# Unused bytes ahead of the turned activations, in the input projection and in the experts

## Chip, cores and metric

The kernel runs on one core of one Trainium2 chip. The metric is the device time of one execution in microseconds (us); the median of three executions is 2196.8 us (2196.66 to 2198.32).

## What is computed

One decoder layer over 2048 prompt rows and 8 rows of decoding, all in 32-bit floats, width 1024:

```
h    = rmsnorm(x, g_n1) * (1 + sc1) + sh1
proj = h @ w_in                      # 1024 x 2560: q | k | v | value | gate
q, k, v -> dilated window attention; value * sigmoid(gate) -> causal conv -> layernorm -> silu
x    = x + gt1 * (concat(att, conv) @ w_out)
h2   = rmsnorm(x, g_n2) * (1 + sc2) + sh2
x    = x + gt2 * sum over the 2 chosen of 32 experts: (silu(h2 @ w1) * (h2 @ w3)) @ w2
y    = rmsnorm(x, g_final)
```

## The kernel before

The kernel goes through its stages one after the other, each in a block of its own: setup and input projection (`setup_and_projection`), attention over the prompt, the mixers of the decoding rows, output projection and routing, the experts (`experts`), and the combination with the last norm (`combine_and_normalise`).

The large products are made exact enough by splitting each operand in an upper part (rounded to fp32r) and a lower part (the rest). Each product is then three: upper rows by upper weights, lower rows by upper weights, upper rows by lower weights. In every such matmul the rows, turned so that the channels lie on the partitions, are the stationary operand: 128x128 elements, 512 bytes in each partition. The weights are the moving operand: 512 columns, 2048 bytes in each partition.

**Input projection** (16 tiles of 128 rows). TensorE turns the rows (L740), ScalarE writes the upper part `HTH` (L503), VectorE the lower part `HTL` (L615). `project` (L765 to 783) then makes 5 chunks of 512 columns, each of three groups of 8 matmuls: `HTH` by `WIN_H` (L772), `HTL` by `WIN_H` (L776), `HTH` by `WIN_L` (L782). Beside it VectorE does the convolution of the tile before, 31 taps (L640), and ScalarE takes the chunks out of PSUM.

**Experts.** 40 blocks of 128 rows pass through the 32 experts, the ones with few rows through a small path (`small`, `on_groups`, L2609, plain fp32, with `XS` and `GTS` stationary and the raw weights `WIDE` and `W2E` moving). For each block `block_` (L2665 to 2700) does nine groups of 8 matmuls: `XH` by `HI0`, `XL` by `HI0`, `XH` by `LO0`, then the same with `HI1` and `LO1` (L2595), then `GH` by `HI2`, `GL` by `HI2`, `GH` by `LO2` (L2600). Between the sixth and the seventh it turns the next block's rows `XG` (L2584), which GpSimd has gathered by an indirect DMA (L2387), and the gated rows `GE5` (L2590). ScalarE and VectorE split the next expert's weights in halves (L2447, L2525) as these land. The order on each engine is written out by hand; semaphores tie the engines together.

**Output projection** (L2190) is built in the same way: groups of `MT_H` by `WO_H`, `MT_L` by `WO_H`, `MT_H` by `WO_L`. The change doesn't touch it. The **combination** (L2813) has plain fp32 matmuls of 512 columns, `SHARE` stationary and the gathered rows `Y` moving.

**Where the tiles lie.** A stage's tiles lie one behind the other in each partition, in the order in which they are declared, each length rounded up to 32 bytes; what a stage declared is given back at its end. So the place of a tile, counted within 512 bytes, follows from the lengths ahead of it. "Distance" below is the place of the stationary tile less that of the moving one, within 512 bytes; since all steps between the 128x128 pieces and between the 512-column pieces are multiples of 512 bytes, one distance holds for a whole pair of tiles.

```
stage              stationary (place)                  moving (place)              distance
input projection   HTH (320), HTL (320)                WIN_H, WIN_L (320)          0
experts            XH, XL, GH, GL (256)                HI0-2, LO0-2 (256)          0
output projection  MT_H, MT_L (448)                    WO_H, WO_L (64)             384
experts, small     XS (256); GTS (256)                 WIDE (320); W2E (64)        448; 192
combination        SHARE6 (320)                        Y16, Y26 (224)              96
```

Of the kernel before, what the change touches and what calls it, by code (L numbers as in the profile page):

```python
# [9 lines left out]
F32R = mybir.dt.float32r  # L10
# [7 lines left out]
P = 128  # L18
SEQ = 2048
DEC = 8  # L20
D = 1024
KD = D // P
# [14 lines left out]
DEXP = 512  # L37
KF = DEXP // P
# [81 lines left out]
def decoder_step(nc, t, const_at, stop_after=99):  # L120

    with ExitStack() as whole:
# [71 lines left out]
        if stop_after >= 5:  # L194
            for name, shape in (("gate6", [P, 2, D]), ("gf6", [P, D])):
                state[name] = persistent(name, shape)
            state["mods6_in"] = lasting("mods6_in")
            state["down"] = persistent("W2E", [P, KF, D])
            state["x6_in"] = [lasting(f"x6_early_in{n}") for n in range(3)]
            state["dest"] = persistent("dest", [P, ALLT, 2], U32)  # L200
            experts(nc, t, scratch, const, state)
# [35 lines left out]
def setup_and_projection(nc, t, dr, const, K, const_at, state):  # L237
# [7 lines left out]
    with ExitStack() as ctx:  # L245
        def sb(name, shape, dt=F32):
            return ctx.enter_context(nc.sbuf_tensor(name, shape, dt))
# [5 lines left out]

        WH, WL = (sb(x, [P, CHUNKS, KD, 512], F32R) for x in ("WIN_H", "WIN_L"))
        X, H, GS, SIG = state["mod_sb"][:].rearrange("p n c -> p (n c)"), sb("H", [P, D]), sb("GS", [P, 2 * D]), sb("SIG", [P, DCONV])
        HTH, HTL = (sb(x, [P, KD, P], F32R) for x in ("HTH", "HTL"))
        ARENA, TAPW, RB = state["arena"], state["tapw"], sb("RB", [P, HEADS])
        STATS = sb("STATS", [P, 8])
        SSQ, MS, RSTD, SSQD, MSD, RSTDD = (STATS[:, n:n + 1] for n in range(6))
# [1995 lines left out]
def experts(nc, t, dr, const, state):  # L2255
# [7 lines left out]
    with ExitStack() as ctx:  # L2263
        def sb(name, shape, dt=F32):
            return ctx.enter_context(nc.sbuf_tensor(name, shape, dt))
# [6 lines left out]
        W1, W3 = (state["wide"][:].rearrange("p (n k f) -> p n k f", n=2, f=DEXP)[:, n] for n in range(2))  # L2272
        IDX, W2 = sb("IDX", [P, 1], I32), state["down"]
        fetching, turning, ended = sem("fetching"), sem("turning"), sem("rows_ended")
        XG, XH, XL = sb("XG", [P, D]), sb("XH", [P, KD, P], F32R), sb("XL", [P, KD, P], F32R)
        S, G, GH, GL, Y = sb("SE", [P, DEXP]), sb("GE5", [P, DEXP]), sb("GH", [P, KF, P], F32R), sb("GL", [P, KF, P], F32R), sb("YE", [P, D])
        XGS, XS = sb("XGS", [T, D]), sb("XS", [P, KD, T])
        SS, GS, GTS, YS = sb("SS5", [P, P]), sb("GS5", [P, P]), sb("GTS", [P, KF, T]), sb("YS", [P, D // 4])
        HI = [sb(f"HI{n}", [P, KD * DEXP], F32R) for n in range(3)]
# [631 lines left out]
```

## Time and profile before

| | |
|---|---|
| median of three executions | 2196.8 us |
| span of the profiled execution, first to last instruction | 2190.1 us |
| the profiled execution's own time | not given beside its span |
| TensorE matmul busy | 1981.6 us, 90% of the span |
| VectorE / ScalarE / GpSimd busy | 1579.9 / 1050.8 / 539.2 us |
| mean granted TensorE clock | 0.964 of full speed |
| input projection, matmuls of 512 columns | 1920 |
| experts, matmuls of 512 columns | 2880 |
| output projection, matmuls of 512 columns | 816 |

The span is 6.7 us shorter than the median of the executions, which is what lies around it. Matmuls overlap in the profile: each is shown for longer than the time from its start to the next one's start. What a stream of them costs is read from the starts.

### The profile page before, as it was taken

Reading aid. Unit: us, or ns where it says so; the run is one execution under the profiler, and the core shown is the slowest. Engines: PE = TensorE matmul, PEld = TensorE weight load, DVE = VectorE, ACT = ScalarE, POOL = GpSimd, SP = SyncE. Lnnn points to the kernel's source line nnn. Section 1 sums busy time; section 2 is a strip of 40 time slices with the busy share of each in tenths; the row PEclk is TensorE's granted clock in tenths of the full one; section 3 lists DMA queues with packets and bytes.
Section 4 is the critical chain, followed back from the end, with each engine's and each line's share of the span. In section 5 each row is a group of like instructions: output and inputs, shape, how many; then the busy total and the mean of one; then the engine's idle time right before and its main releaser. Section 6 shows DMA issues by size and latency. Waiting matters only on the chain. (4 is left out here: it accounts for less than half of the span.)

```text
span 2190.1 us, 40417 instructions
## 1 busy us (share of the span) xinstructions
PE 1981.6 (90%) x13272; PEld 1589.3 (73%) x13273; DVE 1579.9 (72%) x3133; ACT 1050.8 (48%) x2040; POOL 539.2 (25%) x571
## 2 busy tenths in 40 slices
PE   6999999998999988689999399999899998999976
PEld 3788888886787776378888378788677876778732
DVE  3558889886988888389998568664447674648757
ACT  2312111111888887144453267555436564547623
POOL 1013454430111144015655301000110111010155
PEclk8999999999999999789999599999999999999989
DMA  8686555565668577767777289975758797769968
GB/s 258 235 286 240 198 189 194 202 226 179 214 177 274 177 265 259 235 215 244 263 258 249 76 304 395 349 287 177 250 200 294 280 345 273 267 242 383 394 235 314
DMA packets 221316, 553.21 MB, mean 253 GB/s; under 512 B 28803, under 2 KB 43483, under 8 KB 219930
## 3 DMA queue, kind: packets, MB, share of 16 engines
q1 hardware_dynamic: 170891, 425.60, 55.8%
q0 software_dynamic: 25088, 75.71, 9.7%
q10 hardware_dynamic: 25239, 50.67, 6.7%
q8 instruction: 52, 0.85, 0.2%
q14 instruction: 46, 0.37, 0.1%
HBM read 456.95 MB, written 167.56 MB: 285 GB/s over the span
## 5 line engine op out<-in xcount | busy, mean ns | idle before, releaser
L2525 DVE TENSOR_TENSOR LO<-WIDE,HI 128x2048 fp32r<-128x2048 f32 x128 | 287.0, 2284 | 85.6 <-ACT HI L2447 85.6
L640 DVE SCALAR_TENSOR_TENSOR arena<-arena,tapw 128x512 f32<-128x512 f32 (+3 forms) x435 | 266.4, 692 | 0.0
L2447 ACT CAST HI<-WIDE 128x2048 fp32r<-128x2048 f32 x128 | 238.9, 1909 | 31.0 <-PEq L217 16.2
L445 POOL TENSOR_TENSOR STATS<-STATS,K 128x1 f32<-128x1 f32 x16 | 136.0, 8500 | 311.7 <-ACT H L497 311.7
L2525 DVE TENSOR_TENSOR LO<-W2E,HI 128x2048 fp32r<-128x2048 f32 x64 | 143.8, 2289 | 92.2 <-ACT HI L2447 91.5
L772 PE MATMUL PJ<-WIN_H,HTH 128*128 128x512 f32 x640 | 160.5, 393 | 10.0 <-ACT HTH L503 10.0
L782 PE MATMUL PJ<-WIN_L,HTH 128*128 128x512 f32 x640 | 158.7, 390 | 0.0
L776 PE MATMUL PJ<-WIN_H,HTL 128*128 128x512 f32 x640 | 158.1, 389 | 0.0
L2447 ACT CAST HI<-W2E 128x2048 fp32r<-128x2048 f32 x64 | 118.8, 1905 | 58.8 <-issue 38.4
L772 PEld LDWEIGHTS PJ<-WIN_H,HTH 128*128 128x128 f32 x640 | 118.6, 188 | 38.4 <-ACT HTH L503 13.5
L527 ACT ACTIVATE arena<-PJ 128x512 f32<-128x512 f32 x48 | 28.6, 602 | 231.5 <-PE PJ L782 231.5
L782 PEld LDWEIGHTS PJ<-WIN_L,HTH 128*128 128x128 f32 x640 | 119.8, 188 | 25.5 <-issue 0.8
L776 PEld LDWEIGHTS PJ<-WIN_H,HTL 128*128 128x128 f32 x640 | 120.1, 188 | 24.9
L2387 POOL DMA_INDIRECT XG<-h_rows,IDX x41 | 49.3, 1202 | 323.5 <-PE XP L2584 245.4
L2600 PE MATMUL YP<-HI,GH 128*128 128x512 f32 x320 | 86.4, 414 | 4.9 <-ACT GH L2485 0.7
L2391 POOL DMA_DIRECT2D IDX<-slot_tokens x40 | 23.2, 579 | 274.0 <-issue 266.9
L1275 PE MATMUL TB<-K,PR 128*128 128x128 f32 x600 | 80.9, 278 | 9.5 <-ACT PTS L1157 8.1
L2485 ACT CAST GH<-GP 128x256 fp32r<-128x256 f32 x80 | 29.7, 372 | 120.5 <-PE GP L2590 118.2
L2595 PE MATMUL AE<-HI,XH 128*128 128x512 f32 x320 | 80.3, 393 | 7.7 <-issue 7.7
L1170 ACT ACTIVATE PR<-MOD_,NM 128x256 f32<-128x256 f32 (+1 forms) x192 | 86.5, 460 | 1.3 <-PE TB L1275 0.8
L1170 ACT ACTIVATE PR<-SBX,NM 128x256 f32<-128x256 f32 (+1 forms) x192 | 85.7, 451 | 0.0
L2813 PE MATMUL SUM<-Y,SHARE 128*128 128x512 f32 (+1 forms) x136 | 65.3, 628 | 20.2 <-DMA Y<-expert_rows,dest 20.2
(367 smaller groups left out, 4512.1 us busy)
## 6 DMA issues: line engine op xcount, KB each, us to landing
WIDE<-in_w_expert_gate SPq DMA_DIRECT2D x64, 1024.0 KB, 8.8
WIDE<-in_w_expert_up SPq DMA_DIRECT2D x64, 1024.0 KB
W2E<-in_w_expert_down SPq DMA_DIRECT2D x64, 1024.0 KB
expert_rows<-YE ACTq DMA_DIRECT2D x40, 512.0 KB
expert_rows<-NOROWS POOLq DMA_DIRECT2D x11, 1536.0 KB, 11.7
QN<-q_rows SPq DMA_DIRECT2D x48, 256.0 KB
KN<-out_new_k_prompt SPq DMA_DIRECT2D x48, 256.0 KB, 4.6
VN<-out_new_v_prompt SPq DMA_DIRECT2D x48, 256.0 KB, 4.0
```

The costliest lines, as they stand in the source:

```text
L445: pool.tensor_tensor(MS[:], SSQ[:], const("eps"), ALU.add).then_inc(ms_ready, 1)
L640: ins = nc.vector.scalar_tensor_tensor(out=out, in0=src, scalar=tap, in1=out, op0=ALU.mult, op1=ALU.add)
L772: nc.tensor.matmul(PJ[:, n], HTH[:, k], WH[:, n, k], start=k == 0, stop=False)
L776: nc.tensor.matmul(PJ[:, n], HTL[:, k], WH[:, n, k], start=False, stop=False)
L782: mm = nc.tensor.matmul(PJ[:, n], HTH[:, k], WL[:, n, k], start=False, stop=k == KD - 1)
L1170: ins = nc.scalar.activation(PR[hh][:, h, 0:w], SBX[hh][:, h, 0:w], ACT.Exp, bias=NM[:, head:head + 1], scale=1.0, accum_out=ML[g.q][:, HE ...
L1275: mm = nc.tensor.transpose(TB[u % 2][:, n], PR[head // HH][:, head % HH, k * P:(k + 1) * P], const("ident"))
L2447: nc.scalar.copy(HI[n][:, cols], raw[n][:, cols]).then_inc(hi_ready[n], 1)
L2525: nc.vector.tensor_tensor(LO[n][:, cols], raw[n][:, cols], HI[n][:, cols], ALU.subtract).then_inc(lo_ready[n], 1)
L2595: mm = nc.tensor.matmul(out, x[:, k], w[n][:, k * DEXP:(k + 1) * DEXP], start=first and k == 0, stop=last and k == KD - 1)
L2600: mm = nc.tensor.matmul(YP[:, half * 512:half * 512 + 512], g[:, k], w[2][:, k * D + half * 512:k * D + half * 512 + 512], start=first and ...
L2813: mm = nc.tensor.matmul(SUM[0:r, n % SUMS, cols], SHARE[0:r, n % SUMS, which, 0:r], y[0:r, n % DEEP, cols], start=which == 0, stop=which == 1)
```

## The change

Five tiles of bytes that nothing reads or writes are declared: 64 bytes ahead of `HTL` in the input projection, and 256, 128, 320 and 384 bytes ahead of `XH`, `XL`, `GH` and `GL` in the experts. No instruction is added, removed or moved; addresses alone differ.

```diff
@@ setup_and_projection
-        HTH, HTL = (sb(x, [P, KD, P], F32R) for x in ("HTH", "HTL"))
+        HTH = sb("HTH", [P, KD, P], F32R)
+        sb("HTL_PAD", [P, 16])
+        HTL = sb("HTL", [P, KD, P], F32R)
@@ experts
-        XG, XH, XL = sb("XG", [P, D]), sb("XH", [P, KD, P], F32R), sb("XL", [P, KD, P], F32R)
-        S, G, GH, GL, Y = sb("SE", [P, DEXP]), sb("GE5", [P, DEXP]), sb("GH", [P, KF, P], F32R), sb("GL", [P, KF, P], F32R), sb("YE", [P, D])
+        XG = sb("XG", [P, D])
+        sb("XH_PAD", [P, 64])
+        XH = sb("XH", [P, KD, P], F32R)
+        sb("XL_PAD", [P, 32])
+        XL = sb("XL", [P, KD, P], F32R)
+        S, G = sb("SE", [P, DEXP]), sb("GE5", [P, DEXP])
+        sb("GH_PAD", [P, 80])
+        GH = sb("GH", [P, KF, P], F32R)
+        sb("GL_PAD", [P, 96])
+        GL, Y = sb("GL", [P, KF, P], F32R), sb("YE", [P, D])
```

## Rows read from the trace of the kernel before

**Rows 1.** The page, part 1: busy time, share of the span and instructions.
```profile
PE 1981.6 (90%) x13272; PEld 1589.3 (73%) x13273; DVE 1579.9 (72%) x3133; ACT 1050.8 (48%) x2040; POOL 539.2 (25%) x571
```
**Rows 2.** Busy time by stretch: span part, its length, engines, granted clock, DMA share, GB/s.
```profile
150.00:530.00 380.00, 371.35 (x1699) 307.00 (x1698) 320.87 (x479) 66.07 (x140) 143.54 (x24) 1.00 0.60 209
935.00:1220.00 285.00, 269.90 (x1472) 228.38 (x1472) 253.63 (x736) 125.03 (x295) 135.34 (x213) 0.97 0.69 231
1270.00:2105.00 835.00, 789.90 (x4882) 642.99 (x4881) 536.18 (x401) 492.47 (x470) 89.96 (x101) 0.98 0.80 292
```
**Rows 3.** Waits of TensorE in 150 to 530 us: us in total, times, longest.
```profile
PE PJ L772 <- ACT HTH L503: 8.6, 13, 0.7
```
**Rows 4.** Waits of TensorE in 1270 to 2105 us, same columns.
```profile
PE XP L2584 <- DMA XG<-h_rows,IDX: 11.4, 2, 5.8
PE GP L2590 <- DVE GE L2544: 8.7, 9, 2.7
```
**Rows 5.** Groups of instructions, by form: count, busy us, mean ns of one, idle before.
```profile
L776 PE MATMUL PJ<-WIN_H,HTL 128*128 128x512 f32 x640 | 158.1, 389 | 0.0
L2595 PE MATMUL AE<-HI,XL 128*128 128x512 f32 x320 | 79.0, 389 | 0.0
L2600 PE MATMUL YP<-HI,GL 128*128 128x512 f32 x320 | 79.3, 390 | 0.0
```
**Rows 6.** Timeline of TensorE, input projection: start us, length us, what, count.
```profile
211.73 1.98 PE L776 MATMUL PJ<-WIN_H,HTL 128*128 128x512 f32 x8
213.55 1.98 PE L782 MATMUL PJ<-WIN_L,HTH 128*128 128x512 f32 x8
...
229.87 1.98 PE L782 MATMUL PJ<-WIN_L,HTH 128*128 128x512 f32 x8
```
**Rows 7.** Timeline of TensorE, experts, same columns.
```profile
1405.18 1.98 PE L2600 MATMUL YP<-LO,GH 128*128 128x512 f32 x8
1407.00 1.98 PE L2595 MATMUL AE<-HI,XH 128*128 128x512 f32 x8
...
1416.06 1.98 PE L2595 MATMUL BE<-LO,XH 128*128 128x512 f32 x8
```
**Rows 8.** Timeline of TensorE, output projection, same columns.
```profile
1003.94 2.03 PE L2190 MATMUL OP<-WO_H,MT_L 128*128 128x512 f32 x8
1005.81 2.03 PE L2190 MATMUL OP<-WO_L,MT_H 128*128 128x512 f32 x8
...
1011.41 2.03 PE L2190 MATMUL OP<-WO_L,MT_H 128*128 128x512 f32 x8
```
**Rows 9.** One line's instructions: duration ns shortest/median/longest, first and last start.
```profile
L2190 PE MATMUL OP<-WO_H,MT_L x272: 387/393/628, 942.3 to 1201.8; 128*128 128x512 f32 x136
```
**Rows 10.** The same of the experts' line.
```profile
L2595 PE MATMUL AE<-HI,XL x320: 389/389/389, 1271.4 to 2074.9; 128*128 128x512 f32 x160
```
**Rows 11.** Second matmul behind a wait for the gated rows: start, length, what, count.
```profile
1401.74 0.40 PE L2600 MATMUL YP<-HI,GH 128*128 128x512 f32 x1
```
**Rows 12.** Timeline of TensorE, the group behind it.
```profile
1403.37 1.98 PE L2600 MATMUL YP<-HI,GL 128*128 128x512 f32 x8
```
**Rows 13.** Timeline of TensorE, combination: start us, length us, what, count.
```profile
2124.82 13.90 PE L2813 MATMUL SUM<-Y,SHARE 128*128 128x512 f32 x32
```
**Rows 14.** Shortest/median/longest of the combination's matmuls.
```profile
L2813 PE MATMUL SUM<-Y,SHARE x136: 587/592/1192, 2104.0 to 2179.1; 128*128 128x512 f32 x128, 8*8 8x512 f32 x8
```
**Rows 15.** VectorE's subtractions in the experts, shortest/median/longest ns.
```profile
L2525 DVE TENSOR_TENSOR LO<-WIDE,HI x128: 2279/2284/2293, 1241.9 to 2064.9; 128x2048 fp32r<-128x2048 f32 x128
L2525 DVE TENSOR_TENSOR LO<-W2E,HI x64: 2281/2289/2294, 1274.5 to 2077.6; 128x2048 fp32r<-128x2048 f32 x64
```
**Rows 16.** Small experts and gated rows turned: count, busy us, mean ns, idle before.
```profile
L2609 PE MATMUL AE<-WIDE,XS 128*32 128x128 f32 x640 | 21.6, 289 | 0.7 <-ACT XS L2458 0.6 <-issue 0.2
L2609 PE MATMUL YP<-W2E,GTS 128*32 128x256 f32 x320 | 20.9, 404 | 4.0 <-ACT GTS L2465 4.0
L2590 PE MATMUL GP<-K,GE 128*128 128x128 f32 x160 | 33.7, 293 | 8.7 <-DVE GE L2544 8.7
```

## The prediction

> **What bounds the kernel now.** I read the page first: TensorE is busy for 90% of the span, VectorE for 72% [rows 1]. That is an average over stages, so I took the stretches of the two stages that the change touches. From 150 to 530 us (input projection) TensorE is busy for 371.35 of 380 us, from 1270 to 2105 us (experts) for 789.90 of 835 us, both at a granted clock of 0.98 to 1.00, that is 2.4 GHz nearly throughout, while VectorE has 59 and 299 us to spare [rows 2]. The waits say the same. In the projection TensorE waits only for ScalarE's copy of the turned rows, 0.7 us per tile and 8.6 us in all [rows 3]. In the experts it waits twice for gathered rows, 11.4 us, and nine times for the gated rows behind a small expert, 8.7 us [rows 4]. So in both stages the path is the stream of 512-column matmuls, and any nanosecond per matmul goes into the time.
>
> What that stream costs is read from starts, not from the durations, which overlap. In the projection ten groups of eight lie between the first and the last row shown, 18.14 us: 1.814 us a group, 226.7 ns a matmul [rows 6]. In the experts six groups take 10.88 us, 1.813 us each, the same 226.7 ns [rows 7]. The output projection has matmuls of the same shape and type, but four groups take 7.47 us there: 1.868 us each, 233.4 ns [rows 8]. It is the one row with something else in place of distance 0, namely 384.
>
> **What the change does to the places.** It has no instruction in it, so all depends on whether a matmul's rate hangs on where its two operands lie. In the projection `HTL` goes 64 bytes on; `HTH` stays at distance 0. In the experts the unused bytes add up: `XH` moves by 256, `XL` by 384, `GH` by 704 (192 within 512) and `GL` by 1088 (64 within 512). But `HI0-2` and `LO0-2` are declared behind them and move by 1088 too, to place 320. So the distances become: `HTL` 64, `XH` 192, `XL` 320, `GH` 128, and `GL` 0 again. All other stages keep their addresses.
>
> **The parts, one by one.**
>
> - Groups that get a new distance: `HTL` 640 matmuls, 80 groups [rows 5]. `XH` is stationary in four groups of each of the 40 blocks (160), `XL` in two (80), `GH` in two (80); the 40 comes from 320 over 8 [rows 5]. Together 400 groups, 3200 matmuls.
> - The price of a new distance. No row shows distance 64, 128, 192 or 320. The nearest is the output projection's 384: 1.868 less 1.814, 0.054 us a group more [rows 6, 8]. There the durations scatter, shortest 387 ns, median 393, where the experts' line has 389 for shortest, median and longest [rows 9, 10]: at distance 0 the stream settles in one even pace, at 384 it doesn't. A second row, nearer in place, shows what an unsettled stream costs: behind a wait for the gated rows the seven steps from the second matmul to the next group's first take 1.63 us, 233 ns each, 6 ns more than settled [rows 11, 12], 0.05 us for eight. From below: zero if places don't matter. Below nothing: the shortest duration on L2190 is 2 ns under 389 [rows 9], which for 3200 matmuls is 6.4 us gained; and the combination, plain fp32 at distance 96, starts 32 matmuls in 13.90 us, the last of them lasting 0.59 us [rows 13, 14], so 429 ns apart. If that is two passes of the same width, one pass is 214.7 ns, and 12.0 ns a matmul, 38.4 us in all, would be there to be gained. I take 0.045 us a group, a little under both rows of unsettled streams, because one of the four new distances may settle as 0 does: 400 x 0.045 = 18 us.
> - Groups that stay at distance 0 but now follow a disturbed one: `HTH` by `WIN_L` behind `HTL` (80), `GL` behind `GH` (40). Zero if they settle at once, up to 0.045 us each if they need the whole group; I take 0.02: 120 x 0.02 = 2.4 us.
> - Given back: the two waits for gathered rows, 5.8 us the longest [rows 4], are for a DMA that doesn't get slower when TensorE does; some 0.4 us each is absorbed, 0.8 us. The `GH` groups behind a wait are unsettled already, so some 40 x 0.035 = 1.4 us of the 18 is being paid now.
> - VectorE and ScalarE read and write moved tiles as well. VectorE's subtraction takes 2284 ns from `WIDE` and 2289 ns from `W2E` [rows 15], whose places lie 256 bytes apart (320 and 64): no effect of the place, and neither engine is on the path; nothing. If that cover were gone, a change of 5 ns on 192 subtractions would be 1 us.
> - Small experts: `XS` goes from distance 448 to 0, `GTS` from 192 to 256. Three products of about 21 us each on L2609, and 33.7 us for turning the gated rows, whose source moves too [rows 16]: if they change by the 3% that lies between 226.7 and 233.4, that is 2 to 3 us either way. Nothing in the rows favours a sign; I take zero and keep 3 us for the range.
>
> Sum: 18 + 2.4 - 0.8 - 1.4 = 18.2 us. Both stages are bound by TensorE, no wait is added, and nothing is queued differently, so all of it is late at the end. The sum is made on the profiled execution, span 2190.1 us; the median is 6.7 us over it, and that rest is not touched: 2196.8 + 18.2 = 2215.
>
> **A rule against this.** The rows say that two streams alike in all but place differ by 6.7 ns a matmul. The Trainium skill (TensorE: Matmul & The Clock Gate, Part 2) has TensorE read the moving operand and the next stationary one through two independent ports, the loading taking nothing from the running matmul; SBUF — State Buffer (Who interferes with whom) adds that TensorE waits on nobody. By that rule the sum would be zero and the time 2196.8 us. That 226.7 ns is 12 ns over half of the combination's 429 ns is a sign that something is taken, though these rows can't say by what.
>
> **Rivals.**
>
> - *Places don't matter.* The output projection is slower for some other reason: another PSUM tile, or the busier VectorE, 254 of 285 us [rows 2]. For it: only one stage shows another distance. Against it: in the projection VectorE is as busy (84%) and in the experts much less (64%), and both run at the same 226.7 ns [rows 2, 6, 7]. Time 2196.8 us, 2194 to 2200 with the small experts. Chance 0.16.
> - *Distance 0 is the collision.* Loading the next stationary piece and streaming the moving one start together, and at distance 0 they may ask for the same part of the memory at once; apart, they don't. For it: the 12 ns over half of 429. Against it: at 384 it got worse, and the even 389 ns looks like the best that pace offers. Its place is the 3200 matmuls; its price runs from 2 ns (2190 us) to 12 ns each (2158 us); it decides for faster as soon as the mean of the four new distances lies under 226.7 ns, and past the noise from 1.4 ns under. A third of the full price gives 2184 us. Chance 0.22.
> - *Worse than 384.* A new distance costs twice what 384 does: 400 x 0.108 = 43 us, 2240 us. This is the tail of the forecast, inside its chance.
>
> **How the numbers follow.** The forecast (a new distance costs about what the unsettled rows cost) has 0.62. Its own bounds: one distance of four unsettled, about 5 us, up to 400 x 0.054 + 120 x 0.045 + 3 = 30 us, so 2202 to 2227. The range takes in no effect, a third of the collision's price on one side, and on the other a price some four thirds of 384's with all the bounds: 2184 to 2236. Left out are about 0.11 below and 0.07 above. A measurement of this kernel can tell 0.2%, 4.4 us, from no change. Slower by more 0.62, within 0.16, faster by more 0.22.
>
> **What would show it.** Right: groups of `XH`, `XL`, `GH` and `HTL` 1.85 to 1.87 us apart, durations on L2595 that scatter where they were 389 throughout, `GL` groups near 1.81 to 1.85; the output projection still at 1.868; experts and projection longer by some 13 and 5 us, all other stretches as before. Wrong step by step: every group at 1.813 (places don't matter); groups under 1.81 (the collision); one tile's groups alone dearer than the rest (then a single distance, not distance as such). If a stage gets longer while its groups keep their pace, the cost is somewhere else, and all of the above falls.

## The result, and the profile after

The changed kernel takes 2211.86 us, against 2197.02 us of the kernel before on the same chip: ratio 1.007, 95% interval 1.0056 to 1.0083, so 12 to 18 us slower. (One of its four executions was disturbed, 3981.93 us, and is left out of the ratio; without it the median is 2210.65 us.) Run once more later, beside its experts' half, it was 2210.7 against 2193.35 us, ratio 1.0086 (1.007 to 1.0103). The span of the profiled execution went from 2190.1 to 2209.0 us. That is 18.9 us, more than the medians say, because the profiled execution of before was, as far as can be told, a short one: after, the span of 2209.0 us belongs to an execution of 2210.56 us, and in every other run too only some 1.5 us lie around the span. So most of the 6.7 us between the span and the median of before is scatter between executions (2189.7 to 2201.5 us in later rounds), and not work around the span. The granted clock doesn't explain the difference: in the stretches of [rows 2] for the two stages it is 1.00 and 0.99 after, 1.00 and 0.98 before.

The timeline of TensorE in the input projection, after (start us, length us, what, count), answers to [rows 6]:

```profile
219.15 1.98 PE L774 MATMUL PJ<-WIN_H,HTH 128*128 128x512 f32 x8
220.96 2.03 PE L778 MATMUL PJ<-WIN_H,HTL 128*128 128x512 f32 x8
222.82 2.00 PE L784 MATMUL PJ<-WIN_L,HTH 128*128 128x512 f32 x8
224.67 1.98 PE L774 MATMUL PJ<-WIN_H,HTH 128*128 128x512 f32 x8
```

Read the steps between the starts. `HTH` by `WIN_H` is followed after 1.81 us, as before. `HTL`, now at distance 64, takes 1.86 us, and part of that carries over to the next group: `HTH` by `WIN_L`, whose distance is still 0, takes 1.85 us. By the next group the stream is even again. The same view in the experts, against [rows 7]:

```profile
1412.13 1.99 PE L2610 MATMUL YP<-HI,GL 128*128 128x512 f32 x8
1413.96 2.02 PE L2610 MATMUL YP<-LO,GH 128*128 128x512 f32 x8
1415.82 2.00 PE L2605 MATMUL AE<-HI,XH 128*128 128x512 f32 x8
1417.66 2.03 PE L2605 MATMUL AE<-HI,XL 128*128 128x512 f32 x8
1419.52 2.00 PE L2605 MATMUL AE<-LO,XH 128*128 128x512 f32 x8
1421.37 1.99 PE L2605 MATMUL BE<-HI,XH 128*128 128x512 f32 x8
```

`GL` (distance 0) 1.83, `GH` (128) 1.86, `XH` (192) 1.84 and 1.85, `XL` (320) 1.86 us, where each was 1.813. The shortest, median and longest durations of the same matmuls, against [rows 10], show that the even pace is gone:

```profile
L2605 PE MATMUL AE<-HI,XL x320: 388/393/398, 1279.1 to 2092.7; 128*128 128x512 f32 x160
L2605 PE MATMUL BE<-HI,XL x320: 393/394/398, 1284.6 to 2098.3; 128*128 128x512 f32 x160
```

Their first and last starts also give the stage: 813.6 us from the first to the last `AE<-HI,XL`, 803.5 before [rows 10], so 10.1 us more. In the projection, `HTL` by `WIN_H`, before and after:

```profile
L776 PE MATMUL PJ<-WIN_H,HTL x640: 388/389/395, 54.5 to 529.7; 128*128 128x512 f32 x160
L778 PE MATMUL PJ<-WIN_H,HTL x640: 390/395/398, 56.1 to 538.1; 128*128 128x512 f32 x160
```

482.0 us from first to last, where it was 475.2 us, 6.8 us more. The untouched output projection keeps its pace (against [rows 8], five groups in 9.34 us, 1.868 each):

```profile
1011.76 2.03 PE L2192 MATMUL OP<-WO_H,MT_L 128*128 128x512 f32 x8
...
1021.10 1.04 PE L2211 MATMUL HPS<-K,H 128*128 128x128 f32 x8
```

These 17 us are the change. The other 2 us of the span lie ahead of the projection (its first 512-column matmul starts at 53.9 us, before at 52.6) and in the combination, where TensorE waits for gathered rows (77.6 us from its first to its last matmul, before 75.1); both vary by as much among the kernels below that differ in nothing there (52.9 to 54.6 us, 74.9 to 78.2 us). The waits of TensorE in the experts, after, against [rows 4]:

```profile
PE XP L2594 <- DMA XG<-h_rows,IDX: 19.1, 4, 7.2
PE GP L2600 <- DVE GE L2554: 7.1, 7, 2.5
```

The first seems to have grown by 7.7 us, but that comes from where the window begins. The first of these waits, 6.2 us, ends at 1262.5 us before, ahead of [rows 4], and at 1270.2 us after, inside the window. Over the whole trace the waits for gathered rows are 17.6 us before and 19.1 us after, and 18.7, 18.8 and 18.9 us in three experiments below whose experts run at 1.813 us. So they have nothing to do with the change. The second did change: TensorE waits 7.1 us for the gated rows, before 8.7.

### The profile page after: what moved, and what is told of

It is laid out like the page before. It is cut to its first block and busy times, and to the rows that moved or that the text cites. A ratio compares the mean times of both kernels' runs of the same rounds, so it can differ in the third digit from the quotient of the medians.

```text
span 2209.0 us, 40417 instructions
## 1 busy us (share of the span) xinstructions
PE 2000.2 (91%) x13272; PEld 1590.0 (72%) x13273; DVE 1581.0 (72%) x3133; ACT 1050.0 (48%) x2040; POOL 547.7 (25%) x571
## 5 line engine op out<-in xcount | busy, mean ns | idle before, releaser
L447 POOL TENSOR_TENSOR STATS<-STATS,K 128x1 f32<-128x1 f32 x16 | 145.0, 9062 | 309.4 <-ACT H L499 309.4
```

The lines of the kernel that those rows point to most:

```text
L447: pool.tensor_tensor(MS[:], SSQ[:], const("eps"), ALU.add).then_inc(ms_ready, 1)
```

## The experiments

The theory at this point: the pace of the 512-column stream hangs on the distance between the places of the stationary and the moving tile, and 0 is a cheap one. Rivals: the absolute place counts, or what other engines do with moved tiles; the cost is in going from one distance to another; the difference is chance between two builds.

**All of the experts' tiles moved together.**

```diff
         XG = sb("XG", [P, D])
+        sb("XH_PAD", [P, 16])
         XH = sb("XH", [P, KD, P], F32R)
```

> 64 bytes ahead of the turned rows in the experts, and none elsewhere: both parts of the rows, both parts of the gated rows and the weights all move by 64 bytes, and all distances stay 0. The distance alone matters: every group of eight 512-column matmuls in the experts stays at 1.813 us, durations 389/389/389 on the lower rows, and the time is that of before within 0.1% (2197 us). The place as such matters (an absolute place, or what the other engines do with moved tiles): the experts' groups leave 1.813 us, and the experts get longer by up to the 8.6 us that the change brought there (2205 us).

Measured: 2196.26 us, ratio 1.0005 (0.9995 to 1.0014). The places changed, the distances did not, and the groups stay at their pace (experts' timeline):

```profile
1484.04 1.98 PE L2600 MATMUL AE<-HI,XL 128*128 128x512 f32 x8
...
1491.29 1.99 PE L2600 MATMUL BE<-LO,XH 128*128 128x512 f32 x8
```

Four groups in 7.25 us, 1.813 each. A shift of all places by 64 bytes does nothing, to the matmuls or through what VectorE and ScalarE make of moved tiles.

**The projection's part alone.**

```diff
         HTH = sb("HTH", [P, KD, P], F32R)
+        sb("HTL_PAD", [P, 16])
         HTL = sb("HTL", [P, KD, P], F32R)
```

> The change's part in the input projection alone: 64 bytes ahead of the lower turned rows, the experts as before. The distance matters, stage by stage: the projection gets longer by 7.1 us as it did with the whole change (2204 us), its groups of lower rows are 1.86 to 1.88 us apart, the groups of upper rows behind them are dearer than 1.813 by about 0.03 us though their own distance is still 0, and the experts keep 1.813 us. Only the sum of both parts matters, or the difference is a chance between two builds: the projection stays at 479 us.

Measured: 2200.87 us, ratio 1.0027 (1.0016 to 1.0037); the medians are 5.6 us apart, where 7.1 were expected. The stage itself grew by 6.8 us, as in the whole change (first line below, against 475.2 us before). The pattern of the three groups is that of the whole change, 1.81, 1.87, 1.84 to 1.85 us:

```profile
L778 PE MATMUL PJ<-WIN_H,HTL x640: 390/395/398, 57.2 to 539.2; 128*128 128x512 f32 x160
222.05 2.03 PE L778 MATMUL PJ<-WIN_H,HTL 128*128 128x512 f32 x8
223.92 2.00 PE L784 MATMUL PJ<-WIN_L,HTH 128*128 128x512 f32 x8
225.76 1.98 PE L774 MATMUL PJ<-WIN_H,HTH 128*128 128x512 f32 x8
227.57 2.03 PE L778 MATMUL PJ<-WIN_H,HTL 128*128 128x512 f32 x8
```

**The experts' part alone**, and the change again.

```diff
+        sb("XH_PAD", [P, 64])
         XH = sb("XH", [P, KD, P], F32R)
+        sb("XL_PAD", [P, 32])
         XL = sb("XL", [P, KD, P], F32R)
...
+        sb("GH_PAD", [P, 80])
         GH = sb("GH", [P, KF, P], F32R)
+        sb("GL_PAD", [P, 96])
```

> The change's part in the experts alone, the projection as before. With the measured paces of single distances (192: 228.8, 320: 233.4, 128: 232.5, 0: 226.7 ns) the sum is 1280 x 2.1 + 640 x 6.7 + 640 x 5.8 = 10.7 us, plus something where one distance follows another: experts 9 to 13 us longer, time 2205 to 2208 us. The parts add up (this and the 7 us of the projection give the whole change), unless waits for gathered rows take some of it. If the two parts don't add up, the time is not within 3 us of before plus change less the projection's part.

> The change once more, on the same chip and in the same rounds as its two halves: 14 to 16 us over before, equal within 3 us to the sum of the halves.

Measured: the experts alone 2203.95 us, ratio 1.0052 (1.0035 to 1.0069), 10.6 us over the 2193.35 us of before; the change 17.4 us over it. The halves make 5.6 + 10.6 = 16.2 us, within the 3 us asked for. Against the expectation's words, the projection's half ran on another chip than the other two; each difference is taken from the kernel before on its own chip. The change came out a little above the 14 to 16 us expected. The two parts act each in its own stage.

**One distance for both parts of the rows.** In the change, groups of different distances follow each other. Four kernels give all rows of a stage one distance, so that a price can be read for each; the first was executed four times, the others once. The edit of the first against the kernel before, cut (the others have other numbers; for 448 in the projection the rows' tiles stand ahead of the weights):

```diff
+        sb("HTH_PAD", [P, 16])
         HTH = sb("HTH", [P, KD, P], F32R)
...
+        sb("GH_PAD", [P, 32])
         GH = sb("GH", [P, KF, P], F32R)
...
+        sb("HI_PAD", [P, 80])
         HI = [sb(f"HI{n}", [P, KD * DEXP], F32R) for n in range(3)]
```

> One distance for both parts of a stage's rows: 64 for both in the projection, 64 for turned rows and 192 for gated rows in the experts, so that no group follows one of another distance there. Each distance has a pace of its own: 64 gives about 234 ns a matmul for upper and lower rows in both stages, 7 ns over before on some 1920 + 1920 matmuls, and 192 about 230 ns; the time is 2197 + 27 + 3 = 2227 us. What costs is the change from one distance to another between groups: with one distance throughout, all settle at 226.7 ns as at distance 0, and the time is 2197 us.

Measured: 2218.36 us, ratio 1.0105 (1.0086 to 1.0124). It is slower than the change, so it is not the going from one distance to another that costs: upper and lower rows alike run at 1.867 us in the projection (ten groups in 18.67 us) and 1.868 in the experts, and the gated rows at 192 take 1.835. The time is under the 2227 us expected, though the paces are as expected. Part of that is the wait for the gated rows, 5.9 us where it was 8.7.

```profile
218.94 2.03 PE L784 MATMUL PJ<-WIN_L,HTH 128*128 128x512 f32 x8
...
237.61 2.03 PE L774 MATMUL PJ<-WIN_H,HTH 128*128 128x512 f32 x8
...
1480.16 2.03 PE L2603 MATMUL AE<-HI,XH 128*128 128x512 f32 x8
...
1489.50 2.02 PE L2603 MATMUL BE<-LO,XH 128*128 128x512 f32 x8
1495.01 2.00 PE L2608 MATMUL YP<-HI,GL 128*128 128x512 f32 x8
...
1498.68 2.03 PE L2603 MATMUL AE<-HI,XH 128*128 128x512 f32 x8
```

> One distance for both parts of the rows of a stage: 448 in the input projection (the rows' tiles placed ahead of the weights), 320 for turned rows, 448 for gated rows. If each distance has its own pace and 0 is the cheapest: 320 repeats the change's lower rows (233.5 ns), 448 lies at 229 to 236 ns in both stages, alike in both; time near 2225 us. If 0 is only the cheapest of those seen so far: 448 shows under 226.7 ns.

> Distances 32, 256 and 384. 384 repeats the output projection, 229 and 238 ns in turn, mean 233. If only the remainder within 128 or 256 bytes counts, 256 settles at 226.7 ns like 0; if the distance within 512 counts as a whole, it lies at 229 to 236. 32 ns... between 226.7 and 233: the smallest step that can be tried; if the pace changes smoothly with distance it is under the 233.3 of distance 64. Time 2212 to 2225 us. A distance under 226.7 ns would show as a faster kernel.

> Distances 96, 448 and 128. 448 in the experts has the pace that it has in the projection of the run with 448 there; 128 has the 232 ns of the change's gated rows or less, since the change mixed distances; 96 lies between 64 and 128, 232 to 234 ns. If absolute places counted rather than distance, 448 would differ between the two stages. Time near 2222 us.

Measured: 2209.5, 2211.23 and 2217.77 us, beside 2195.28 us of before, one execution each, and each under the time expected. Two of the expectations that I had written down for the rivals were met in part: 448 is cheap (though not under 226.7 ns), and 256 is as good as 0. The lines that decide, from the second of them (distance 256 in the experts, then 384):

```profile
1491.91 2.02 PE L2608 MATMUL YP<-HI,GL 128*128 128x512 f32 x8
...
1495.63 1.98 PE L2603 MATMUL AE<-HI,XH 128*128 128x512 f32 x8
...
1504.70 1.98 PE L2603 MATMUL BE<-LO,XH 128*128 128x512 f32 x8
```

Five groups at distance 256 in 9.07 us, 1.814 each; two at 384 in 3.72 us, 1.86 each, near the output projection's pace. And from the third and the first (448 in the experts and in the projection):

```profile
1498.80 1.99 PE L2603 MATMUL AE<-HI,XL 128*128 128x512 f32 x8
...
1506.12 2.00 PE L2603 MATMUL BE<-LO,XH 128*128 128x512 f32 x8
```
```profile
214.62 2.00 PE L777 MATMUL PJ<-WIN_H,HTL 128*128 128x512 f32 x8
...
236.59 2.00 PE L777 MATMUL PJ<-WIN_H,HTL 128*128 128x512 f32 x8
```

7.32 us for four groups and 21.97 us for twelve: 1.830 and 1.831 us. The same distance has the same pace in two stages with other tiles, other PSUM tiles and other company. The projections of the second and the third give 32 and 96 bytes:

```profile
217.35 2.03 PE L778 MATMUL PJ<-WIN_H,HTL 128*128 128x512 f32 x8
...
237.88 2.03 PE L774 MATMUL PJ<-WIN_H,HTH 128*128 128x512 f32 x8
```
```profile
217.40 2.04 PE L778 MATMUL PJ<-WIN_H,HTL 128*128 128x512 f32 x8
...
239.89 0.40 PE L778 MATMUL PJ<-WIN_H,HTL 128*128 128x512 f32 x1
```

Eleven groups in 20.53 us and twelve in 22.49 us: 1.866 and 1.874 us.

**Multiples of 256.** If the remainder within 256 bytes is what counts, the experts' part can be made with five times 256 bytes and cost nothing.

```diff
+        sb("XH_PAD", [P, 64])
         XH = sb("XH", [P, KD, P], F32R)
+        sb("XL_PAD", [P, 64])
         XL = sb("XL", [P, KD, P], F32R)
...
+        sb("GH_PAD", [P, 64])
         GH = sb("GH", [P, KF, P], F32R)
+        sb("GL_PAD", [P, 64])
...
+        sb("HI_PAD", [P, 64])
```

> The change's places in the experts rounded to multiples of 256: 256 unused bytes ahead of each of the four tiles and of the weights, so that the upper parts have distance 0 and the lower ones 256. Only the remainder within 256 bytes counts: every group stays at 1.813 us although distances within 512 differ between neighbouring groups and 1280 bytes have been put in, and the time is that of before within 0.1%. If a change of distance between groups costs by itself: groups behind another distance at 1.83 to 1.86 us, the experts 3 to 10 us longer.

Measured: 2194.21 us, ratio 1.0005 (0.9995 to 1.0014); distances 0 and 256 in turn, and the durations are even again:

```profile
L2604 PE MATMUL AE<-HI,XL x320: 389/389/393, 1275.1 to 2078.3; 128*128 128x512 f32 x160
L2604 PE MATMUL AE<-LO,XH x320: 389/389/389, 1277.0 to 2080.1; 128*128 128x512 f32 x160
```

**Less than 32 bytes.** Upper and lower rows share one tile and start 1, 4 and 2 elements into it, in the projection, for the turned rows and for the gated rows. The edit of the projection:

```diff
-        HTH, HTL = (sb(x, [P, KD, P], F32R) for x in ("HTH", "HTL"))
+        HTHL = sb("HTHL", [P, 2 * KD * P + 8], F32R)
+        HTH, HTL = (HTHL[:, 1 + n * KD * P:1 + (n + 1) * KD * P].rearrange("p (k c) -> p k c", k=KD) for n in range(2))
```

> Distances of less than 32 bytes: 4 for both parts of the rows in the projection, 16 for turned rows and 8 for gated rows in the experts. If distance 0 is a point of its own, where both streams are in step to the element, 4 bytes already leave 226.7 ns and all three lie at 230 to 235, time near 2220 us. If there is a width to it, 4 and 8 bytes stay at 226.7 ns and 16 may leave it, time 2195 to 2208 us. A distance under 226.7 ns would show as a faster kernel, and none has been seen so far.

Measured: 2216.19 us, beside 2192.76 us of before. Distance 4 in the projection, twelve groups in 22.31 us; distance 8 and 16 in the experts:

```profile
215.26 2.03 PE L777 MATMUL PJ<-WIN_H,HTHL 128*128 128x512 f32 x8
...
237.57 2.02 PE L777 MATMUL PJ<-WIN_H,HTHL 128*128 128x512 f32 x8
```
```profile
1494.27 2.01 PE L2606 MATMUL YP<-LO,GHL 128*128 128x512 f32 x8
1496.11 3.90 PE L2601 MATMUL AE<-HI,XHL 128*128 128x512 f32 x16
1499.85 0.40 PE L2601 MATMUL AE<-LO,XHL 128*128 128x512 f32 x1
```

1.859 us at 4, 1.84 to 1.85 at 8 (one group is shown; the median of all such groups is 1.847) and 1.87 (3.74 for sixteen) at 16. A single element off is enough. The prices read so far, us for eight matmuls, from starts in the timelines, most of them from one execution:

```
distance within 256    0      4      8      16     32     64     96     128    192
us for eight           1.813  1.859  1.85   1.87   1.866  1.867  1.874  1.86   1.83
```

They hold to about 0.01 us: the untouched output projection, at 384, has a median of 1.867 us a group in most of these kernels and of 1.858 in the three with 448, 32 and 96 bytes in the projection.

**The output projection brought to distance 0.** The kernel before has one stage off distance 0, so it should have something to gain.

```diff
-        MIX, MTH, MTL = sb("MIX", [P, D]), sb("MT_H", [P, KD, P], F32R), sb("MT_L", [P, KD, P], F32R)
+        MIX = sb("MIX", [P, D])
+        sb("MT_PAD", [P, 32])
+        MTH = sb("MT_H", [P, KD, P], F32R)
+        MTL = sb("MT_L", [P, KD, P], F32R)
```

> The kernel before with 128 unused bytes ahead of the turned rows of the output projection, which brings its distance from 384 to 0; nothing else moves against its weights. The distance matters: its groups of eight go from 1.868 to 1.813 us, 102 groups save 5.5 us, and the time is 2191.5 us. The output projection is dear for another reason (its PSUM tile, VectorE's load): its groups stay at 1.868 us and the time at 2197 us.

Measured: 2195.28 us, ratio 0.9998 (0.9985 to 1.001): half of it came true. The groups are at 1.813 us, which settles that the distance was what made them dear. The time did not move by anything that can be measured; 5.5 us less lies outside the interval.

```profile
1006.96 1.98 PE L2193 MATMUL OP<-WO_H,MT_L 128*128 128x512 f32 x8
...
1014.21 1.98 PE L2193 MATMUL OP<-WO_L,MT_H 128*128 128x512 f32 x8
...
1018.36 1.06 PE L2182 MATMUL TPS<-K,MIX 128*128 128x128 f32 x8 [0.46 <-issue]
...
1020.97 2.09 PE L2193 MATMUL OP<-WO_H,MT_H 128*128 128x512 f32 x8
...
1036.93 2.09 PE L2193 MATMUL OP<-WO_H,MT_H 128*128 128x512 f32 x8
```

From tile to tile it is 15.96 us; before, the same two starts were 1017.95 and 1033.88, 15.93 us apart. What the groups save, 0.2 to 0.3 us a tile, comes back for the most part as TensorE's idle time ahead of turning the mixed rows (L2182: 6.4 us in place of 3.7). The whole stage is 1.0 us shorter, 260.2 us from the first to the last start of this line, where it was 261.2 (938.7 to 1199.9):

```profile
L2193 PE MATMUL OP<-WO_H,MT_H x272: 387/389/776, 942.4 to 1202.6; 128*128 128x512 f32 x136
```

The busy times of the stretch (942 to 1206 us: TensorE, its loads, VectorE, ScalarE, GpSimd):

```profile
942.00:1206.00 264.00, 256.63 (x1418) 219.53 (x1417) 240.90 (x699) 117.98 (x279) 127.68 (x202) 0.99 0.73 244
```

VectorE is busy for 91% of it, so something other than TensorE's stream can set the tile's period here, and VectorE's chain is the likely one. Which wait carries it was not taken apart, so this is argued and not shown. Together with the table this means that no version was found that beats both kernels: 0 within 256 bytes is the cheapest of nine distances, and the kernel before has it where TensorE is the bound.

## Why the prediction came out as it did

**Bound and mechanism.** TensorE's stream is the path in both stages, and a matmul's rate hangs on the distance of its operands: both as predicted. It forecast 18.2 us more; the timed medians say 14.8 us (13.6 without the disturbed execution) and 17.4 us. Slower was right, by more than can be missed. By stage it is less close: the projection grew by 6.8 us and not 5, the experts by 10.1 us and not 13. That the two misses offset each other is luck. The 6.7 us between the profiled span and the median, which the working kept as work around the span, were mostly scatter between executions; the forecast difference doesn't rest on them.

**The price of a new distance** was taken at 0.045 us a group; with the 1.4 us "paid now" taken off, 16.6 us. From the starts it comes to some 15 us. At 320 and 64 it was 0.052 to 0.054 a group, near that of the output projection: 4.2 us for `XL`, 4.1 us for `HTL`. For `XH` at 192, 160 of the 400 groups, the three groups behind the first start 228.9 to 230.5 ns apart on average, 0.02 to 0.03 us a group over 226.7; alone, 192 costs 0.02. This is the term that was too large: some 4.2 us in place of 7.2. `GH` paid 0.045 in `LO` by `GH` and about 0.02 in `HI` by `GH`, where the working had foreseen that part is "paid now": 2.5 us.

**Groups that follow a disturbed one.** Taken at 0.02 each; measured 0.03 behind `HTL` and 0.01 to 0.02 behind `GH`, so 3 us rather than 2.4.

**One of the four may settle.** This step, the reason given for taking 0.045 and not 0.054, failed: none did. That the mean is under 0.054 comes from `XH`, whose distance is dear by less but not settled, so the size was near for another reason than the one given. What settles is a distance of 0 within 256 bytes, and no distance of the change was that except the two that stayed at 0. The forecast counted places within 512 bytes, and half of that is the length that matters: 64 and 320 have the same pace within 0.01 us a group, as have 0 and 256, 192 and 448, and 128 and 384.

**Given back** was 0.8 us by the waits for gathered rows. These gave nothing back (17.6 us before, 19.1 after). The waits for the gated rows did, which the working had left alone: 7.1 us in place of 8.7. In the five other kernels whose turned rows are dearer by as much or more (the experts alone, the change again, 16, 64 and 320 throughout) they are 5.9 to 6.8 us, and 7.9 to 8.7 us in the five with those rows at 1.813 us. So 1 to 2 us of the price are absorbed here, by another wait than the one named.

**VectorE, ScalarE and the small experts** at nothing: held. Moving all of the experts' tiles by 64 bytes changed nothing measurable, and the matmuls of the small experts have medians of 273 ns (`XS`) and 379 ns (`GTS`) before and after.

**The rivals.** *Places don't matter* fell with the output projection at distance 0: same PSUM tile, same VectorE, and 1.813 us. The Trainium skill (TensorE: Matmul & The Clock Gate, Part 2; SBUF — State Buffer, Who interferes with whom) states that loading the next stationary operand takes nothing from the running matmul and that TensorE waits on nobody. By that a change of place would cost nothing. For this stream the measurement decides against it: 226.7 ns became 233.4 ns by the places of the two operands alone. *Distance 0 is the collision* fell as well: of nine distances within 256 bytes none is under 226.7 ns. *Worse than 384*, at 0.108 us a group, wasn't seen: the dearest, 96, costs 0.06.

That it is the loading of the next stationary piece that is in the way of the streaming one is likely from this, but only argued. No run took one of the two away, and the loads' own records say nothing for it: their median is 188 ns before and after. How the memory makes 256 bytes the period stays open.

## What to carry over

Where fp32r matmuls of 512 columns with a load each are the bound, look at the starts, not the durations: 226.7 ns is the even pace, and durations that scatter by a few ns can be a sign that the stationary and the moving tile are not at the same place within 256 bytes. Padding a tile ahead of another shifts every tile behind it as well, so count the distance of the pair, not the bytes put in. And find out first what bounds the stage: the same correction was worth nothing that could be measured in the output projection.

## What was not expected

The pace follows the distance within 256 bytes, with one sharp low at 0: one element (4 bytes) off costs 0.046 us per eight matmuls, nearly as much as 64 bytes do (0.054), while 192 costs only 0.02. Off 0 the matmuls don't find one step but go round in a pattern, at 384 mostly 229 and 238 ns in turn. Behind the short matmuls that turn rows, the stream at distance 0 can be in such a pattern too: 224 to 236 ns for up to nine matmuls (so behind the wait of [rows 11]), in other blocks for none, until it falls into 226.7 ns and stays there.
